# Reordered first loads, and a last output tile in quarters, in a hybrid attention and short-conv block

**Profiler page.** How to read it: one execution, slowest core, us unless ns; L and a number is a source line. 1 busy time by engine, 2 the same in 40 slices (tenths; PEclk the granted TensorE clock), 3 DMA queues, 4 the chain that set the end, 5 groups by cost and what they waited for, 6 DMA issues and landing times.

```text
span 1615.9 us, 35369 instructions; the slowest of 8 cores (1610.5 to 1615.9 us)
## 1 busy us (share of the span) xinstructions
PE 1514.6 (94%) x13662; PEld 969.6 (60%) x13904; DVE 580.6 (36%) x1176; ACT 815.4 (50%) x1164; POOL 115.1 (7%) x172
## 2 busy tenths in 40 slices
PE   2799999999999999999999999999999998999996
PEld 1455455566666666766676666766667666444443
DVE  1577658413421243223331243123322332233333
ACT  2555454365566556655666556655566557211111
POOL 1111111100000000000000000000000001000000
PEclk9899999999999999999999999999999999999998
DMA  9553544101310211211031321121103137343332
GB/s 219 173 160 145 144 150 115 37 8 30 58 22 8 47 21 21 40 34 21 8 66 21 60 47 21 27 47 21 21 10 64 21 60 150 112 155 148 148 150 104
DMA packets 41431, 117.84 MB, mean 73 GB/s; under 512 B 3378, under 2 KB 24114, under 8 KB 32818
## 3 DMA queue, kind: packets, MB, share of 16 engines
q1 hardware_dynamic: 31332, 79.86, 14.3%
q0 software_dynamic: 9936, 35.69, 13.5%
HBM read 134.45 MB, written 16.78 MB: 94 GB/s over the span
## 4 chain that ended last, share of the span: by engine, by line
PE 88%; DVE 5%; issue 3%; DMA 2%; ACT 1%; SPq 1%; DVEq 0%; POOL 0%; ACTq 0%; POOLq 0%
PE PS L443 27%; PE PS L476 14%; PE PS L595 14%; PE PS L418 12%; PE PS L463 12%; PE PS L390 6%; DVE OGQ L856 2%; PE PS L370 2%; DMA MIX<-x_own 2%; ACT PG L721 1%; SPq L319 1%; PE PS L412 1%; DVE MIX L771 0%; PE PS L405 0%; PE PS L450 0%
## 5 line engine op out<-in xcount | busy, mean ns | idle before, releaser
L721 ACT ACTIVATE PG<-PS,SMALL 128x1024 bf16<-128x1024 f32 x512 | 570.0, 1115 | 421.5 <-PE PS L463 418.5
L443 PE MATMUL PS<-HN,WR 128*128 128x512 bf16 x1735 | 441.5, 379 | 3.2 <-issue 0.2
L476 PE MATMUL PS<-V,PG 128*128 128x129 bf16 x4096 | 316.8, 220 | 18.6 <-DVE OGQ L856 15.1
L476 PEld LDWEIGHTS PS<-V,PG 128*128 128x128 bf16 x4096 | 265.6, 97 | 103.5 <-issue 29.8
L418 PEld LDWEIGHTS PS<-WQA,HN 128*128 128x128 bf16 x4096 | 251.1, 98 | 57.2 <-issue 0.6
L443 PEld LDWEIGHTS PS<-HN,WR 128*128 128x128 bf16 x1792 | 170.5, 98 | 186.4
L418 PE MATMUL PS<-WQA,HN 128*128 128x128 bf16 x4096 | 273.8, 219 | 0.0
L595 PE MATMUL PS<-HN,MIX 128*128 128x512 bf16 x752 | 175.0, 379 | 0.8
L463 PE MATMUL PS<-OGQ,KT 128*128 128x512 bf16 x448 | 138.5, 379 | 4.8 <-issue 1.4
L463 PE MATMUL PS<-QT,KT 128*128 128x512 bf16 x441 | 137.6, 381 | 5.2 <-DVE QT L838 1.4
L595 PEld LDWEIGHTS PS<-HN,MIX 128*128 128x128 bf16 x768 | 75.2, 98 | 90.6
(11 more groups left out here) (102 smaller groups left out, 1153.6 us busy)
## 6 DMA issues: line engine op xcount, KB each, us to landing
WR<-wcv POOLq DMA_DIRECT2D x28, 512.0 KB, 6.4
MIX<-x_own SPq DMA_DIRECT2D x11, 1024.0 KB, 6.2
WQA<-x_own SPq DMA_DIRECT2D x10, 1024.0 KB, 6.1
MIX<-x_oth SPq DMA_DIRECT2D x10, 1024.0 KB, 6.9
TAB<-tabk SPq DMA_DIRECT2D x32, 256.0 KB, 4.6
WQA<-x_oth SPq DMA_DIRECT2D x6, 1024.0 KB, 6.1
HN<-wout POOLq DMA_DIRECT2D x12, 512.0 KB, 13.2
WR<-x_own SPq DMA_DIRECT2D x6, 1024.0 KB, 4.9
```

The source lines that it names most:

```text
L443: ins = pe.matmul(out=PS[:, conv_bank(n), :], lhsT=WC[w_home(wi)][:, kc, :], rhs=HN[:, b, kc, :], start=(kc == 0), stop=(kc == KC - 1))
L476: ins = pe.matmul(out=PS[:, 4 + qt // 2, (qt % 2) * 256:(qt % 2) * 256 + 129], lhsT=PT[e % 3][:, i, qt * 128:(qt + 1) * 128], rhs=V1[:, h ...
L721: act.activation(out=PT[e % 3], in_=PS[:, 2 * (e % 2):2 * (e % 2) + 2, :], func=AF.Exp, bias=NEGB, scale=1.0).then_inc(a_ex, 1)
```

**Old kernel.**

| what | before |
|---|---|
| time, median of 3 runs | 1643.62 us (1618.66 to 1835.46) |
| time of the profiled execution | 1617.43 us |
| span of it, slowest core | 1615.9 us |
| spans of the 8 cores | 1610.5 to 1615.9 us |
| TensorE busy | 1514.6 us (94%) |
| ScalarE / VectorE / GpSimd busy | 815.4 / 580.6 / 115.1 us |
| moved by DMA | 117.84 MB |

**Reference program.**

```python
def rmsnorm(x, g):
    xf = x.astype(jnp.float32)
    y = xf * lax.rsqrt(jnp.mean(xf * xf, axis=-1, keepdims=True) + EPS)
    return (y * g.astype(jnp.float32)).astype(x.dtype)

...

def gqa_attention(q, k, v, q_norm, k_norm, tables):
    # q (B,S,ATTN_WIDTH), k/v (B,S,KV_WIDTH) -> (B,S,ATTN_WIDTH)
    B, S, _ = q.shape
    q = rmsnorm(q.reshape(B, S, N_Q_HEADS, HEAD_DIM), q_norm).transpose(0, 2, 1, 3)
    k = rmsnorm(k.reshape(B, S, N_KV_HEADS, HEAD_DIM), k_norm).transpose(0, 2, 1, 3)
    v = v.reshape(B, S, N_KV_HEADS, HEAD_DIM).transpose(0, 2, 1, 3)
    q = apply_axial_rope(q, tables) * (HEAD_DIM ** -0.5)
    k = apply_axial_rope(k, tables)
    nb = S // Q_BLOCK
    # (nb, B, KVH, G, Q_BLOCK, D)
    qb = q.reshape(B, N_KV_HEADS, GQA_GROUP, nb, Q_BLOCK, HEAD_DIM).transpose(3, 0, 1, 2, 4, 5)

    def attend_block(qblk):
        s = jnp.einsum('bkgqd,bksd->bkgqs', qblk, k).astype(jnp.float32)
        p = jax.nn.softmax(s, axis=-1).astype(v.dtype)
        return jnp.einsum('bkgqs,bksd->bkgqd', p, v)

    o = lax.map(attend_block, qb)                                  # (nb,B,KVH,G,Qb,D)
    o = o.transpose(1, 0, 4, 2, 3, 5).reshape(B, S, ATTN_WIDTH)    # head h = kvh*G + g
    return o


def short_conv(xb, xc, xin, conv_w, conv_b):
    # y = B * conv3(C * x_in), depthwise centred conv over positions
    u = xc * xin                                                   # (B,S,CONV_WIDTH)
    S = u.shape[1]
    half = CONV_K // 2
    up = jnp.pad(u, ((0, 0), (half, half), (0, 0)))
    y = conv_b
    for j in range(CONV_K):                                        # offsets t-1, t, t+1
        y = y + up[:, j:j + S, :] * conv_w[j]
    return xb * y

...

def reference(x, norm_in, w_in, q_norm, k_norm, conv_w, conv_b, w_out, norm_final):
    S = x.shape[1]
    tables = axial_rope_tables(S)                                  # shared by all layers
    split_idx = list(np.cumsum(SPLIT_SIZES)[:-1])
    h = x
    for layer in range(DEPTH):
        hn = rmsnorm(h, norm_in[layer])
        proj = jnp.einsum('bsd,de->bse', hn, w_in[layer])          # (B,S,IN_PROJ_WIDTH)
        q, k, v, g_attn, cb, cc, cx, g_conv = jnp.split(proj, split_idx, axis=-1)
        attn = gqa_attention(q, k, v, q_norm[layer], k_norm[layer], tables) * jax.nn.silu(g_attn)
        conv = short_conv(cb, cc, cx, conv_w[layer], conv_b[layer]) * jax.nn.silu(g_conv)
        mixed = jnp.concatenate([attn, conv], axis=-1)             # (B,S,MIX_WIDTH)
        h = h + jnp.einsum('bse,ed->bsd', mixed, w_out[layer])
    return rmsnorm(h, norm_final)
```

**Patch.** The halo rows get a buffer of their own (in space that is not used until later), so that tiles 1, 2 and 3 take the three x buffers and tile 3 is loaded without a wait. SyncE issues the small constants behind tile 3, the first two tables of k behind tiles 4 and 6, and the first table of q behind all of k's. The tables come from the host in the order of the buffer, one contiguous piece for each partition. GpSimd issues the first two conv weights at f = 2 instead of f = 0, and VectorE prepares the gains at f = 2 instead of f = 1. The last of the 16 output tiles is added, squared, scaled and stored by quarters of 512 columns; the four sums of squares are then added up. The host's part, which lays out the two tables, is left out below.

```diff
@@ -120,7 +120,8 @@
     convw_d = din("convw", [128, 24])
     convb_d = din("convb", [128, 8])
     gfin_d = din("gfin", [128, D])
-    tabk_d = din("tabk", [S, 2, 64])
+    tabk_d = din("tabk", [NPAIR, 128, 2, 2, 64])
+    tabq_d = din("tabq", [NQB, 128, 4, 2, 64])
     ident_d = din("ident", [128, 128])
     y = nc.dram_tensor("y", [OWN, D], F32, kind="ExternalOutput").ap()
 
@@ -160,6 +161,7 @@
 
     XS01 = flat_f32(MIX[:, 0:4, :])
     XS = [XS01[:, 0:2048], XS01[:, 2048:4096], flat_f32(WQA[:, :, :])]
+    XH = flat_f32(PG[:, :, :])
     HNB = [MIX[:, 4, :], MIX[:, 5, :]]
     SQJ = MIX[:, 9, :]
     GB = flat_f32(MIX[:, 10:12, :])
@@ -194,6 +196,15 @@
         t = f - 1 - NOT
         return x_oth[t * 128:(t + 1) * 128, :], 128
 
+    def x_buf(f):
+        return XH if f == HALO else XS[(f - 1) % 3]
+
+    def wait_x(eng, f):
+        if f == HALO:
+            eng.wait_ge(d_xh, 16)
+        else:
+            eng.wait_ge(d_x[(f - 1) % 3], 16 * ((f - 1) // 3 + 1))
+
     def rows(f):
         return 2 if f == HALO else 128
 
@@ -213,6 +224,7 @@
             return es.enter_context(nc.semaphore(name))
 
         d_x = [sem("d_x%d" % i) for i in range(3)]
+        d_xh = sem("d_xh")
         d_gb = sem("d_gb")
         d_const = sem("d_const")
         d_id = sem("d_id")
@@ -301,22 +313,21 @@
         def _(sp):
             def load_x(f):
                 src, n = x_src(f)
-                if f >= 3:
+                if f >= 4:
                     sp.wait_ge(v_hn, f - 2)
-                sp.dma_start(out=XS[f % 3][0:n, :], in_=src).then_inc(d_x[f % 3], 16)
+                done = d_xh if f == HALO else d_x[(f - 1) % 3]
+                sp.dma_start(out=x_buf(f)[0:n, :], in_=src).then_inc(done, 16)
 
             def load_tabk(p):
                 if p >= 2:
                     sp.wait_ge(v_qb, p - 1)
-                src = tabk_d[p * 256:(p + 1) * 256].rearrange("(t p) c f -> p t c f", p=128)
-                sp.dma_start(out=TABK[p % 2], in_=src).then_inc(d_tabk[p % 2], 16)
+                sp.dma_start(out=TABK[p % 2], in_=tabk_d[p]).then_inc(d_tabk[p % 2], 16)
 
             def load_tabq(k):
                 qb = k % NQB
                 if k > 0:
                     sp.wait_ge(v_qb, NPAIR + k)
-                src = tabk_d[qb * 512:(qb + 1) * 512].rearrange("(t p) c f -> p t c f", p=128)
-                sp.dma_start(out=TAB[:, :, :, :], in_=src).then_inc(d_tabq, 16)
+                sp.dma_start(out=TAB[:, :, :, :], in_=tabq_d[qb]).then_inc(d_tabq, 16)
 
             def load_xo(t):
                 if t >= 3:
@@ -327,17 +338,20 @@
             load_x(1)
             sp.dma_start(out=GB, in_=gin_d).then_inc(d_gb, 16)
             load_x(2)
+            load_x(3)
             for dst, src in ((GQ[:, :], gq_d), (GK, gk_d), (CONVW, convw_d), (CONVB, convb_d)):
                 sp.dma_start(out=dst, in_=src).then_inc(d_const, 16)
-            load_tabk(0)
-            load_tabk(1)
-            load_tabq(0)
-            for f in range(3, NFR):
+            for f in range(4, NFR):
                 load_x(f)
+                if f == 4:
+                    load_tabk(0)
+                if f == 6:
+                    load_tabk(1)
                 if f >= 10 and f % 2 == 0:
                     load_tabk((f - 6) // 2)
             load_tabk(NPAIR - 2)
             load_tabk(NPAIR - 1)
+            load_tabq(0)
             for k in range(1, NBLK):
                 load_tabq(k)
             sp.wait_ge(s_ga, NBLK)
@@ -348,13 +362,18 @@
             sp.dma_start(out=GFIN, in_=gfin_d).then_inc(d_gfin, 16)
             sp.wait_ge(v_og, NBLK)
             load_xo(2)
-            for t in range(NOT):
+            for t in range(NOT - 1):
                 sp.wait_ge(v_yo, t + 1)
                 sp.dma_start(out=y[t * 128:(t + 1) * 128, :], in_=XO[t % 3]).then_inc(d_y[t % 3], 16)
                 if t + 3 < NOT:
                     load_xo(t + 3)
+            t = NOT - 1
+            for db in range(4):
+                c = slice(db * 512, (db + 1) * 512)
+                sp.wait_ge(v_yo, t + db + 1)
+                sp.dma_start(out=y[t * 128:(t + 1) * 128, c], in_=XO[t % 3][:, c]).then_inc(d_y[t % 3], 16)
             for i in range(3):
-                sp.wait_ge(d_y[i], 16 * len(range(i, NOT, 3)))
+                sp.wait_ge(d_y[i], 16 * (len(range(i, t, 3)) + (4 if i == t % 3 else 0)))
 
 
         @block.tensor
@@ -595,6 +614,8 @@
                         ins = pe.matmul(out=PS[:, 4 * (t % 2) + db, :], lhsT=MIX[:, ec, t * 128:(t + 1) * 128],
                                         rhs=WOUT[ec][:, db * 512:(db + 1) * 512],
                                         start=(ec == 0), stop=(ec == KC - 1))
+                    if t == NOT - 1 and db < 3:
+                        ins.then_inc(s_op, 1)
                     if t == 0 and db == 1:
                         pe.wait_ge(v_ma, NBLK - 1)
                         o_transposes(NBLK - 1, 7)
@@ -605,12 +626,12 @@
         def _(act):
             def front_square(f):
                 n = rows(f)
-                act.wait_ge(d_x[f % 3], 16 * (f // 3 + 1))
+                wait_x(act, f)
                 if f > 0:
                     act.wait_ge(a_sq, f)
                 if f >= 4:
                     act.wait_ge(v_hn, f - 3)
-                act.activation(out=SQJ[0:n, :], in_=XS[f % 3][0:n, :], func=AF.Square,
+                act.activation(out=SQJ[0:n, :], in_=x_buf(f)[0:n, :], func=AF.Square,
                                accum_out=RSC[0:n, f % 4:f % 4 + 1]).then_inc(a_sq, 1)
 
             def front_copy(f):
@@ -742,6 +763,11 @@
                     act.wait_ge(v_yo, t - 3)
                 act.activation(out=OSJ, in_=XO[t % 3], func=AF.Square,
                                accum_out=RSC[:, t % 4:t % 4 + 1]).then_inc(a_osq, 1)
+            act.wait_ge(a_osq, NOT - 1)
+            for db in range(4):
+                act.wait_ge(v_oa, NOT + db)
+                act.activation(out=OSJ[:, db * 512:(db + 1) * 512], in_=XO[(NOT - 1) % 3][:, db * 512:(db + 1) * 512],
+                               func=AF.Square, accum_out=RL[:, db:db + 1]).then_inc(a_osq, 1)
 
 
         @block.vector
@@ -768,7 +794,7 @@
                     dve.wait_ge(s_tr, f - 1)
                 if f == 0:
                     dve.wait_ge(d_gb, 16)
-                dve.scalar_tensor_tensor(out=HNB[f % 2][0:n, :], in0=XS[f % 3][0:n, :],
+                dve.scalar_tensor_tensor(out=HNB[f % 2][0:n, :], in0=x_buf(f)[0:n, :],
                                          scalar=RSC[0:n, f % 4:f % 4 + 1], in1=GB[0:n, :],
                                          op0=ALU.mult, op1=ALU.mult).then_inc(v_hn, 1)
 
@@ -928,7 +954,7 @@
                     front_copy(f + 1)
                 if f + 2 < NFR:
                     front_scale(f + 2)
-                if f == 1:
+                if f == 2:
                     dve.wait_ge(d_const, 64)
                     ch(dve.reduce_max(out=SM[:, 0:1], in_=GQ[:, :], axis=AX.X, apply_absolute_value=True))
                     ch(dve.reduce_max(out=SM[:, 1:2], in_=GK, axis=AX.X, apply_absolute_value=True))
@@ -988,6 +1014,32 @@
                 dve.wait_ge(p_opow, t + 1)
                 dve.wait_ge(v_oa, t + 1)
                 dve.scalar_tensor_tensor(out=xo, in0=xo, scalar=RSC[:, c:c + 1], in1=GFIN,
+                                         op0=ALU.mult, op1=ALU.mult).then_inc(v_yo, 1)
+
+            t = NOT - 1
+            xo = XO[t % 3]
+            dve.wait_ge(d_xo[t % 3], 16 * (t // 3 + 1))
+            for db in range(4):
+                dve.wait_ge(s_op, t + db + 1)
+                dve.tensor_tensor(out=xo[:, db * 512:(db + 1) * 512], in0=PS[:, 4 * (t % 2) + db, :],
+                                  in1=xo[:, db * 512:(db + 1) * 512], op=ALU.add).then_inc(v_oa, 1)
+                if db == 1:
+                    dve.wait_ge(a_osq, t + 1)
+                    ch(dve.tensor_scalar(out=RL[:, 4:5], in0=RL[:, 0:1], scalar1=EPS * D, scalar2=None, op0=ALU.add))
+                if db >= 2:
+                    dve.wait_ge(a_osq, t + db)
+                    ch_wait()
+                    ch(dve.tensor_tensor(out=RL[:, 3 + db:4 + db], in0=RL[:, 2 + db:3 + db], in1=RL[:, db - 1:db],
+                                         op=ALU.add))
+            dve.wait_ge(a_osq, t + 4)
+            ch_wait()
+            dve.tensor_scalar(out=RL[:, 7:8], in0=RL[:, 3:4], scalar1=RL[:, 6:7], scalar2=1.0 / D,
+                              op0=ALU.add, op1=ALU.mult).then_inc(v_oms, 1)
+            dve.wait_ge(p_opow, t + 1)
+            dve.wait_ge(v_oa, t + 4)
+            for db in range(4):
+                c = slice(db * 512, (db + 1) * 512)
+                dve.scalar_tensor_tensor(out=xo[:, c], in0=xo[:, c], scalar=RL[:, 7:8], in1=GFIN[:, c],
                                          op0=ALU.mult, op1=ALU.mult).then_inc(v_yo, 1)
 
 
@@ -1028,7 +1080,7 @@
                     front_pow(f + 2)
                 if f >= 3 and f % 2 == 1:
```

(9 more changed lines are left out.)

**Forecast.** The prediction took TensorE to wait for tokens behind full DMA engines at the start, and a serial last tile at the end. 11 us and 4.5 us, together 15.5 off 1617.43, gave about 1602 us, range 1594 to 1617.

**After the run.** New time over old: 0.9905, so faster.

The kernel got faster by 0.95%: the ratio of the times is 0.9905, with a 95% interval of 0.9886 to 0.9924. In some executions some of the cores show a lower granted clock (0.98 or less where the others have 0.99); their times are not compared, and of such a trace only the other cores are read, so the times to compare are two after, 1602.22 and 1604.66 us, against four before, 1617.54 to 1619.04 us.

The account below looks back on a forecast made before the run.

Parts of the forecast that it names:

- 11 at the start: Start of the kernel: TensorE restarts 15 us earlier, 4 us are given back, so 11 us come off.
- 4.5 at the end: Last output tile by quarters: 3 us of the compute and 1.5 us of the store come off.
- stretch between: Projections, attention and output projection between start and end: TensorE at full clock, nothing changes there.
- Tile 3 near 28 us: Start: tile 3, queued right behind tile 2, lands near 28 us instead of 43.24; TensorE restarts near 34, 15 us earlier.
- 1 MB of some 5 MB: Start: tile 3's 25.69 us at about 200 GB/s are some 5 MB, of which conv weights are 1 MB.
- three things: Start, within tile 3's some 5 MB: 1 MB conv weights, about half a MB tables, 1 MB the tile behind.
- Tile 3 queued right behind tile 2: Start: with conv weights and tables taken out ahead of it, tile 3 is expected near 28 us.
- 4 us given back: After the early restart: later tiles need 5 us of transfer each, conv weights compete with tiles 5 and 6; leaves 11 us.
- The other side: Start: late conv weights and small gaps lower TensorE's clock; start gives nothing or loses 10 us, time about 1623.

**Why the prediction was right.**

The forecast was 1602 us, with 15.5 us off: 11 at the start and 4.5 at the end. The times after are 1602.22 and 1604.66 us, the ratio to before is 0.9905 (0.9886 to 0.9924), and the cores' mean span fell by 13.8 us: 10.6 up to the start of the attention, and 3.8 behind the last matmul, less some 0.6 that the stretch between gave back. The two places and their sizes were right; that one time lies within 0.3 us of 1602 is luck, since the forecast's start, end and stretch between are off by 0.4, 0.7 and 0.6 us, all to the same side, and the two times differ by 2.4.

**The main cause is that the first two conv weights left the full stretch at the start.** With this alone changed on the kernel before, the attention began 5.8 us earlier; with this added to the new order of the tiles 5.5 us earlier; with this alone undone in the changed kernel it began 5.9 us later, and the ratio to before went from 0.9905 to 0.9955 (0.9938 to 0.9972). So it is 5.5 to 5.9 of the 10.6 us, in whatever company. Each time the transfer of the tile that TensorE waits for became shorter by nearly the same: 24.3 to 18.5, 20.9 to 15.0, and 23.9 to 18.1 us.

The rest of the start, some 5 us, is the order of the tiles and the tables together. Alone, the new order moved the start of the attention by 1.2 us and the tables in one piece by 2.1 (two traces of the same start differ by up to 0.9), and neither shows a change in time (ratios 1.0003 and 0.9992, intervals that hold 1). Together, in the changed kernel with the weights early again, they are worth 4.7. What joins them is seen at tile 4: with tile 3 moved ahead and the tables left in place, tile 4 left SyncE only at 23.6 to 23.9 us, since the tables held the queue; with the tables behind it, it left at 18.1. How much of that is the tables' place and how much their layout is not shown.

Point by point:

- *Tile 3 near 28 us, TensorE back near 34 instead of 49.2.* Right: ScalarE starts on tile 3 at 26.6 us and its transposes begin at 34.3 (means of the cores; before, 48.1).
- *The weights are 1 MB of some 5 MB in the 25.69 us that tile 3 needs to land.* At the same price for every MB that is 5 us, against 5.5 to 5.9: about right. The profile prices them better than their bytes do: with them alone deferred, GpSimd's queue lost 1.08 MB and 6.6 us of all 16 DMA engines between 20 and 40 us of one core. The prediction named them among three things and gave them no line of their own; they were the largest.
- *Tile 3 queued right behind tile 2.* This was the lead of the argument and has little effect by itself. With the new order alone tile 3 was transposed 14.3 us earlier and the time did not move, because tile 4 still lay behind the tables and beside the weights, and TensorE waited 11.1 to 13.0 us for it.
- *4 us given back, since later tiles need 5 us each and the weights compete with tiles 5 and 6.* The size is about right (13.8 us at tile 3, 10.6 at the attention: 3.2 given back), the place is not. It is tile 4 that comes late: on the slowest core it is issued at 17.91 us, when tile 1's buffer is free, lands 19.82 us later, and TensorE waits 5.12 us (3.4 in the mean) and then pays 2.0 us at a lower clock. Before, those 2.0 us were paid at tile 3; after, five cores pay at tile 4 and three do not pay there. So 1.4 us of the lead are gone at tile 4 and 2.6 at tile 6. For tile 5 no core waits longer than 0.30 us, for tile 6 none waits.
- *4.5 us at the end: 3 from the compute, 1.5 from the store.* 3.8 us measured. On the slowest cores the work from the last matmul to the end of the scale fell from 8.1 to 5.6 us (2.5), the store's exposed part from 4.6 to 3.3 (1.3). The term that was too large is the compute: its own parts (0.65, 0.8 and 2.4 against 2.29, 1.91 and 2.35) make 2.7 and not 3, and the four scales of a quarter take 2.74 us where it had 2.4.
- *The other side: the deferred weights come too late and starve TensorE.* It did not happen. On the slowest core the first conv projection began at 54.40 us with no gap ahead of it, and the weights moved into a stretch in which the DMA engines had stood idle before (from 48 to 51 us).

**What to carry to other kernels.**

In a start that is bound by transfers, moving one tile to the front of the queue helps by no more than the tile behind it gains: here tile 3 came 14.3 us earlier, and with the tables still ahead of tile 4 only 1.2 us of it reached the attention. What counts is what leaves the full stretch for one in which the DMA engines are idle, whichever engine issues it, and it is found by looking for the first use of every load and for the hole in the DMA row. Read the price of a load from its queue's share of the engines, not from its bytes: here 1.08 MB held them for 6.6 us.

**What the hardware showed that was not expected.**

- A MB of GpSimd's weights, which are float32 in HBM and bf16 in the buffer, holds the engines nearly twice as long as a MB of x. From 20 to 40 us of core 4 before, 2.26 MB of that queue had 67.4%, so 6.0 us of all 16 engines per MB; with the weights late SyncE's 3.71 MB had 58.6%, 3.2 us per MB, table pieces included. The totals of the profile of before fit a read of twice the bytes: HBM read is 134.45 MB, while the DMA moved 117.84 MB, of which 16.78 were written to HBM; the 33.4 MB too many are near the 35.69 MB of this queue. That the reading is what costs is argued, not shown.
- The 512-byte pieces of one table held SyncE for 10.0 to 10.9 us in one issue, and with one piece for each partition for 0.4 to 0.8; yet the transfer of the tile behind them got no shorter (24.3 and 25.0 us in the mean). What the hold costs is the time at which the next tile is issued: 2.7 us earlier without it.
- On the slowest core TensorE's clock fell behind an idle stretch of 5.12 us after the change as it did behind one of 14.91 before it: the 16 transposes just behind took 1.86 and 1.87 us, where the next ones took 1.06. On three other cores, where the wait had come down to 1.76 to 2.31 us, the same transposes took 1.05 us, and these are the three cores that finished first (1595.1 to 1596.7 us, the others 1599.0 to 1603.1).
